# Grouping eight attention heads into two rounds by key head instead of by pairs of query heads

### What does this kernel compute?

```python
def _sink_softmax(s, sinks, mask):
    sk = sinks.astype(jnp.float32).reshape(N_KV_HEADS, GROUP, 1, 1)
    s = jnp.where(mask, s, -jnp.inf)
    m = jnp.maximum(jnp.max(s, axis=-1, keepdims=True), sk)
    p = jnp.exp(s - m)
    return p / (jnp.sum(p, axis=-1, keepdims=True) + jnp.exp(sk - m))

def _swa_prompt(q, k, v, sinks):
...
    s = jnp.einsum('bnqkgd,bnskd->bnkgqs', qb, kband, preferred_element_type=jnp.float32) * (HEAD_DIM ** -0.5)
    p = _sink_softmax(s, sinks, mask[None, :, None, None])
    o = jnp.einsum('bnkgqs,bnskd->bnqkgd', p.astype(v.dtype), vband)
```

### What does the change do?

Before, round `gk` takes the query columns x = 2gk and 2gk + 1, each with both key heads, so its four score matmuls lie on partition halves 0, 1, 0, 1 and go to banks 1, 2, 1, 2. After, round `gk` takes all four columns x with key head `gk` alone: the four score matmuls lie on one and the same half and go to banks 1, 1, 2, 2. The products with the values read one half of `vn` instead of both in turn; the result goes to four pieces of 64 columns, 128 apart, instead of 256 columns side by side; the sinks are kept in their own order.

```diff
             def att_scores(t, gk):
                 r = round_of(t, gk)
+                ps = slice(HD * gk, HD * (gk + 1))
                 pe.wait_ge(*made("att_in", 2 * ix[t] + 2))
-                for y in range(GQ):
-                    x, half = 2 * gk + y // NKV, y % NKV
-                    ps = slice(HD * half, HD * (half + 1))
-                    if y < NKV:
-                        claim((1, 2)[half], "sc_done", r + 1)
-                    last = nc.tensor.matmul(bank[(1, 2)[half]][:, 256 * (y // NKV):256 * (y // NKV + 1)], qTt[ps, x, :],
+                for x in range(GQ):
+                    b = (1, 2)[x // 2]
+                    if x % 2 == 0:
+                        claim(b, "sc_done", r + 1)
+                    last = nc.tensor.matmul(bank[b][:, 256 * (x % 2):256 * (x % 2 + 1)], qTt[ps, x, :],
                                             kT[ps, :, :].rearrange("p s n -> p (s n)"), start=True, stop=True)
                 last.then_inc(sem("sc_ps"), 1)
...
             def att_values(t, gk):
                 r = round_of(t, gk)
+                ps = slice(HD * gk, HD * (gk + 1))
...
-                for y in range(GQ):
-                    ps = slice(HD * (y % NKV), HD * (y % NKV + 1))
+                for x in range(GQ):
                     for s in range(2):
-                        last = nc.tensor.matmul(bank[4][:, HD * y:HD * (y + 1)], pTm[:, 2 * y + s, :], vn[:, s, ps],
+                        last = nc.tensor.matmul(bank[4][:, HD * x:HD * (x + 1)], pTm[:, 2 * x + s, :], vn[:, s, ps],
                                                 start=s == 0, stop=s == 1)
...
-                        v_.tensor_tensor(qkv[:, t + 1, 256 * gk:256 * (gk + 1)].rearrange("p (a e) -> p a e", a=GQ),
+                        v_.tensor_tensor(qkv[:, t + 1, 0:512].rearrange("p (a s e) -> p a s e", a=GQ, s=NKV)[:, :, gk, :],
                                          bank[4][:, 0:GQ * HD].rearrange("p (a e) -> p a e", a=GQ),
...
-                            ins = v_.tensor_tensor_reduce(out=sc[:, x, :], in0=bank[(1, 2)[x % NKV]][:, 256 * (x // NKV):256 * (x // NKV + 1)],
+                            ins = v_.tensor_tensor_reduce(out=sc[:, x, :], in0=bank[(1, 2)[x // 2]][:, 256 * (x % 2):256 * (x % 2 + 1)],
...
-                maxima("S", hh, 1, NKV * (hh % GQ) + hh // GQ)
+                maxima("S", hh, 1, hh)
...
-        rows(a["sinks"][0].reshape(NKV, GQ).T.reshape(-1)), rows(a["a_log"][0]), rows(a["dt_bias"].reshape(-1)), a["norm_final"].reshape(KD, P).T], 1))
+        rows(a["sinks"][0]), rows(a["a_log"][0]), rows(a["dt_bias"].reshape(-1)), a["norm_final"].reshape(KD, P).T], 1))
```

More of the change, by code:

```diff
@@ L1647, in vector, with maxima @@
             settle()
-            def maxima(t, r, nx, at_):
+            def maxima(t, r, nx, gk):
                 n = n_of(t)
-                sk = p("sink", at_, nx)[0:n]
+                sk = p("sink", gk, nx)[0:n]
                 link(v_.tensor_scalar(st[0:n, 0:nx], st[0:n, 0:nx], SCALE, None, ALU.mult))
```

### What did one profiled run look like?

How to read it: one execution, slowest core, us unless ns; L and a number is a source line. 1 busy time by engine, 2 the same in 40 slices (tenths; PEclk the granted TensorE clock), 3 DMA queues, 4 the chain that set the end, 5 groups by cost and what they waited for, 6 DMA issues and landing times. The chain is left out here.

```text
span 3646.0 us, 49442 instructions
## 1 busy us (share of the span) xinstructions
PE 3522.6 (97%) x20191; PEld 3044.5 (84%) x20191; DVE 1795.5 (49%) x3142; ACT 1318.3 (36%) x2342; POOL 304.1 (8%) x289
## 2 busy tenths in 40 slices
PE   7879999999999999999999999999999999999998
PEld 6768888999999888888888888888888888888886
DVE  3854333543335745454344755454345654454343
ACT  3432333322223544432223544432223544433222
POOL 2111110000001211000000311000000311000000
PEclk9979899999999999999999999999999999999999
DMA  4101001322233211232324211233324211233332
GB/s 168 47 32 43 30 30 50 109 82 87 82 128 114 71 42 35 76 116 93 98 93 164 77 36 36 70 116 98 93 93 154 91 37 36 64 113 101 93 98 84
DMA packets 88464, 298.59 MB, mean 82 GB/s; under 512 B 12272, under 2 KB 14272, under 8 KB 87456
## 3 DMA queue, kind: packets, MB, share of 16 engines
q1 hardware_dynamic: 88240, 295.44, 25.2%
HBM read 283.79 MB, written 12.62 MB: 81 GB/s over the span
## 5 line engine op out<-in xcount | busy, mean ns | idle before, releaser
L713 PE MATMUL bank<-hnT,wh 128*128 128x512 f32 (+1 forms) x3520 | 931.4, 352 | 0.0
L1616 DVE TENSOR_TENSOR wl<-raw,wh 128x1024 fp32r<-128x1024 f32 x480 | 595.3, 1240 | 639.0 <-ACT wh L1262 637.5
L713 PE MATMUL bank<-xnT,wh 128*128 128x512 f32 (+2 forms) x2560 | 737.0, 374 | 12.3 <-DVE d_dT L1854 9.6
L713 PEld LDWEIGHTS bank<-hnT,wh 128*128 128x128 f32 x3520 | 619.4, 188 | 91.4 <-issue 0.2
L1262 ACT CAST wh<-raw 128x1024 fp32r<-128x1024 f32 x480 | 500.4, 1043 | 386.5 <-PE bank L713 326.1
L713 PE MATMUL bank<-hnT,wl 128*128 128x512 f32 (+1 forms) x1760 | 622.2, 354 | 0.0
L713 PEld LDWEIGHTS bank<-xnT,wh 128*128 128x128 f32 x2560 | 448.0, 193 | 79.7 <-DVE d_dT L1854 10.9
L713 PE MATMUL bank<-hid,wh 128*128 128x512 f32 (+1 forms) x1760 | 468.3, 354 | 2.8 <-DVE wl L1616 1.6
L713 PE MATMUL bank<-xnT,wl 128*128 128x512 f32 (+2 forms) x1280 | 467.2, 365 | 0.0
L713 PEld LDWEIGHTS bank<-hnT,wl 128*128 128x128 f32 x1760 | 330.6, 188 | 45.8
L713 PEld LDWEIGHTS bank<-hid,wh 128*128 128x128 f32 x1760 | 309.5, 188 | 50.8 <-DVE wl L1616 3.6
(11 more groups left out here) (298 smaller groups left out, 4535.5 us busy)
## 6 DMA issues: line engine op xcount, KB each, us to landing
raw<-in_wstream SPq DMA_DIRECT2D x472, 512.0 KB, 3.5
xr<-in_x_prompt SPq DMA_DIRECT2D x16, 512.0 KB, 5.2
xT<-in_xT SPq DMA_DIRECT2D x4, 2048.0 KB, 11.6
hT<-in_xT SPq DMA_DIRECT2D x4, 2048.0 KB, 9.4
out_yp_out<-hT SPq DMA_DIRECT2D x16, 512.0 KB, 2.9
raw<-in_wstream SPq DMA_DIRECT2D x8, 528.0 KB, 4.0
Sb<-in_state_delta SPq DMA_DIRECT2D x1, 2048.0 KB, 11.9
out_ds_out<-Sb SPq DMA_DIRECT2D x1, 2048.0 KB, 6.3
```

The source lines that it names most:

```text
L713: ins = nc.tensor.matmul(*a, **k)
L1616: v_.tensor_tensor(wl[n % HL][:, 0:m], raw[:, n % RAW, 0:m], wh[n % HL][:, 0:m].bitcast(F32), ALU.subtract).then_inc(sem("lo_done"), 1)
```

### How fast was the old version?

| | |
|---|---|
| time, median of 3 (lowest to highest) | 3648.08 us (3647.59 to 3648.86) |
| profiled execution: time, span | 3648.08 us, 3646.0 us |
| TensorE matmul (PE) busy | 3522.6 us, 97% |
| TensorE weight load (PEld) busy | 3044.5 us, 84% |
| VectorE (DVE) busy | 1795.5 us, 49% |
| ScalarE (ACT) busy | 1318.3 us, 36% |
| GpSimd (POOL) busy | 304.1 us, 8% |
| granted TensorE clock, mean | 0.981 |

### What was predicted before the run?

TensorE was taken to set the pace in the delta rule, busy 306.06 of 312.00 us. 32 rounds at 0.77 us more each made 24.5 us, other changes off the path: 3672.5 us, range 3666 to 3678.

### Did it help?

The edit cost 0.83% of the run time.

The changed kernel took 3677.12 us (median of 6 runs, 3675.11 to 3684.77), the kernel before 3648.18 us beside it (3646.93 to 3650.28): a ratio of 1.0083, interval 1.0070 to 1.0096, or 30 us more (26 to 35). The profiled execution took 3679.26 us with a span of 3677.4 us, 31.4 us longer than before. No instruction was added and the order on TensorE is the same.

What follows compares the result with a forecast made beforehand.

Steps and rivals of the forecast that it cites:

- the mechanism: Score rounds: eight passes fit into 1.06 us only if both partition halves work at the same time; the change ends that.
- The price of a serial pass: Small rows, all on one half: 0.43 us per 512-column pass, 0.21 us for 256 columns; eight such need 1.71 us.
- The first step that failed: Score round on TensorE: grows by at least 0.65 us, 0.85 us if entering and leaving cost stays; 0.77 us taken.
- The second step that failed: All 32 score rounds: priced alike, with TensorE's delta-rule busy time read at full clock; no term for a lower clock.
- I expect no new wait: VectorE reading scores: later by the same amount, but TensorE comes later too, so no wait is added.
- another reason than the one given: Delta rule: TensorE's idle 2% may give a little of the added time back.
- The rival of the prediction: Behind each round, TensorE's waits for ScalarE and VectorE swallow the added time: stays at 3648 us; within 0.2%, chance 0.04.

### Why the prediction had the mechanism right and the size too low

**The cause is shown.** The prediction said that the two halves of TensorE's rows work at the same time in the kernel before and that four score matmuls on one half have to follow each other. That is the main cause of the measured 30 us. With the order of the banks alone put back, the changed kernel took 3684.02 us, no less than its 3677.12 us; with the halves put back as well it took 3648.63 us, as the kernel before. A round is four score matmuls in float32, each two passes on TensorE. In the trace the same eight passes of a round start in four pairs before and one by one, 0.21 to 0.22 us apart, after. From the first pass of a round to the next matmul, the 32 rounds took 37.2 us together before and 67.1 us after: 29.9 us of the 31.4 us by which the profiled execution grew. The Trainium skill, "TensorEngine Tiling (Array Packing)", section Key Properties, says that tiles operate independently and can load weights and multiply in parallel. The trace agrees: 64x128 weights on two halves, two passes from 3069.43 for 0.38 us.

**The price of a serial pass was right.** The prediction read it from the scores of the 48 small rows, which lie on one half: 0.21 us for 256 columns. The changed kernel's passes start 0.21 to 0.22 us apart.

**The first step that failed is the price of a round.** The prediction gave 0.65 to 0.85 us more a round and took 0.77 us, because it left open whether 0.2 us of a round's 1.06 us were a cost of entering and leaving that stays. (32 times 0.77 us is 24.6 us; the forecast has 24.5 us.) They are: the first and the last gap of a round are about 0.1 us wider than the others in both kernels. So the full difference counts, 1.71 - 0.86 = 0.85 us at the full clock, and 1.89 to 1.92 us less 1.06 us in the traces. Over 32 rounds the 0.08 us make 2.6 us. The median of 3677.12 us is inside the forecast range of 3666 to 3678 us, but the ratio 1.0083 puts the kernel at 3678.4 us, just above it.

**The second step that failed is the clock, whose cost the sum put at nothing.** The prediction read a full clock from one stretch of the fourth group and priced all 32 rounds at it. In the first group of the kernel before the granted clock was 0.86 on average (228 to 598 us). The first two rounds lie where it is at 1.2 GHz, its lower level. The kernel before, then the changed one (busy time of PE, PEld, DVE, ACT and POOL by stretch, the clock, DMA share and GB/s; then start us, us, engine, line, operation):

```profile
220.00:240.00 20.00, 14.17 (x87) 11.33 (x87) 9.26 (x32) 8.17 (x29) 2.02 (x3) 0.50 0.14 53
...
232.16 2.08 PE L871 MATMUL bank<-kT,qTt 64*128 64x256 f32 x8 [0.69 <-ACT kT L1311]
234.17 0.87 PE L1028 MATMUL bank<-Y,d_m 48*48 48x48 f32 x8
```

```profile
220.00:240.00 20.00, 14.72 (x81) 11.44 (x81) 8.91 (x30) 7.68 (x26) 2.02 (x3) 0.50 0.15 53
...
232.44 3.75 PE L871 MATMUL bank<-kT,qTt 64*128 64x256 f32 x8 [0.69 <-ACT kT L1311]
236.11 0.87 PE L1028 MATMUL bank<-Y,d_m 48*48 48x48 f32 x8
```

At a clock of 0.50 the round went from 2.01 us (234.17 - 232.16) to 3.67 us, 1.66 us more, and the next one 1.70 us more. The seventh round lost still more. The kernel before ran a part of it at the lower clock, the changed kernel the whole of it:

```profile
470.01 1.83 PE L871 MATMUL bank<-kT,qTt 64*128 64x256 f32 x8
471.77 0.49 PE L1041 MATMUL bank<-PT,X 128*128 128x128 f32 x2
```

```profile
477.05 3.78 PE L871 MATMUL bank<-kT,qTt 64*128 64x256 f32 x8
480.75 0.58 PE L1041 MATMUL bank<-PT,X 128*128 128x128 f32 x1
...
475.20:485.20 10.00, 10.00 (x32) 7.99 (x32) 2.73 (x13) 1.77 (x5) 1.26 (x1) 0.50 0.09 33
```

It went from 1.76 us to 3.70 us, 1.94 us more. Three such rounds at 0.85 us each would have lost 2.55 us; they lost 5.30 us, so the sum lacked about 2.8 us here. The other 29 rounds grew by 0.85 us on average, which gives the 29.9 us of all rounds.

**"I expect no new wait" held, and waits gave something back for another reason than the one given.** No wait of TensorE on VectorE or ScalarE grew by more than 0.1 us in the list of waits. The rival of the prediction, that these waits swallow the added time, did not come about: all waits of TensorE listed came to 114.3 us before and 111.9 us after. One shrank: for the matrix X of the delta rule. Groups two to four, before and after (total us, times, longest):

```profile
PE bank L1015 <- DVE X L1872: 6.5, 11, 1.5
```

```profile
PE bank L1015 <- DVE X L1872: 3.6, 9, 0.4
```

The 2.9 us are two waits of about 1.46 us, one for each of two groups, and they went with a change of the clock. Just before them TensorE is idle for 2.15 us at the end of the convolution, in both kernels. In the third group the kernel before kept the full clock behind that gap and then waited for X. Waits and busy time by stretch (us, PE, PEld, DVE, ACT, POOL, clock, DMA share, GB/s):

```profile
2097.76 0.66 PE L924 MATMUL bank<-cm,post 128*128 128x128 f32 x4 [2.15 <-ACT post L1370]
...
2105.17 0.65 PE L1015 MATMUL bank<-cm,X 128*128 128x128 f32 x4 [1.46 <-DVE X L1872]
...
2097.50:2100.00 2.50, 2.19 (x18) 1.99 (x19) 0.81 (x2) 2.45 (x4) 0.00 (x0) 1.00 0.02 7
```

In the changed kernel the clock fell to its lower level behind the same gap:

```profile
2116.57 0.79 PE L924 MATMUL bank<-cm,post 128*128 128x128 f32 x4 [2.18 <-ACT post L1370]
...
2117.50:2120.00 2.50, 2.50 (x13) 2.50 (x14) 0.00 (x0) 2.47 (x7) 0.00 (x0) 0.50 0.02 7
```

TensorE worked on more slowly there and so waited less for X afterwards. Stretches of 20 us show that loss of clock as 1.8 us for each of the two groups, 3.6 us, against the 2.9 us given back: little is left of either.

**The account of the profiled execution, an estimate from these numbers.** Scores 29.9 us, slow rounds included; clock lost in two later groups 3.6 us; waits given back -2.9 us; clock lost in the first group outside the slow rounds about 0.4 us (by 20 us stretches, (1 - clock) x 20 summed up to 620 us is 66.6 against 63.4 us, of which the slow rounds explain 2.8 us). The sum is 31.0 us, measured 31.4 us.

**What stays open.** The runs of the changed kernel differ by 10 us where those of before differ by 3 us, and the granted clock of a run goes with its time: 0.980 at 3675 to 3677 us, 0.977 at 3685 us. With the change left out of the first group alone, four runs lay within 3 us of each other, at 3668.05 us, which points to the first group as the place of the spread; why its clock varies more from run to run, and why its seventh round lay wholly at the lower clock, was not tested. Nor was why the clock fell behind the gap at the end of the convolution in all three later groups wherever the scores lay on one half there (the changed kernel, the one with the banks alone put back, the one with the first group as before), and in one of the three wherever they lay on both (the kernel before, the one with the order 0, 0, 1, 1, the one with banks and halves put back). The change also moves everything behind it in time, and the runs don't separate the two.

### What carries over to other kernels?

Where matmuls contract over 64 rows, count for each batch how many lie on each half of the partitions, not how many there are: four on one half took 1.9 us where two on each took 1.06 us. A tidier grouping that gathers one half's work into one batch can lose that overlap without one instruction more. Price it by starts, at the clock that each stretch has and not at that of one stretch alone, and look for a row of the same kernel that already runs on one half.

### What did the runs show of the hardware that was not expected?

The order in which the four matmuls are written made no difference in the two orders tried: with halves 0, 0, 1, 1 the kernel took 3648.25 us, as with 0, 1, 0, 1, and the passes still start in pairs from the first on. The Trainium skill, "TensorE: Matmul & The Clock Gate", section The mechanism, says that matmuls start and end strictly in the order written. The starts recorded here differ: a matmul on the free half didn't wait behind one whose half was taken. With 0, 0, 1, 1 the weight load that waits for bank 2, which belongs to the third matmul written, starts 13 ns behind the first load of the round. Whether TensorE itself begins them out of order, or they reach it in another order than written, no run here settles. The lag inside the first pair of a round speaks for TensorE: over the 32 rounds it is 6 to 7 ns where the partner is the next matmul written, and 13 to 14 ns where it is the next but one.

Entering and leaving matmuls on half the rows costs about 0.1 us each inside the round (gaps of 0.32 and 0.31 us against 0.21 us), whether one half is used or both. The gaps next to the round are wider by about as much again; in the kernel before, around 3068.68 us: 0.20 us from the last pass before it to its first, and 0.21 us between the first two passes behind it, where the passes of these neighbours otherwise start 0.11 us apart. The Trainium skill, "TensorEngine Tiling (Array Packing)", section Key Properties, says that changing the tiling mode drains the engine; the wider gaps agree with it.
